# First RMSNorm of an encoder layer: where ScalarE's table load stands, how the per-token factor is spread over the partitions, and when the transposed rows leave PSUM

## The chip, the cores and the metric

The kernel runs on one core of a Trainium2 chip. That core has TensorE (PE, its weight loads shown apart as PEld), VectorE (DVE), ScalarE (ACT), GpSimd (POOL) and SyncE (SP), which only issues transfers. All of them run their own instruction streams and meet at semaphores. The metric is the device time of one execution in microseconds (us), the median of several.

## The reference

One encoder layer on 256 tokens of width 1024: an RMSNorm, a token mixer (a bidirectional state-space branch beside an attention branch, merged by gates), then a mixture of experts with 4 of 32 experts for each token, and a last RMSNorm. The change lies in the very first step:

```python
def rmsnorm(x, g):
    xf = x.astype(jnp.float32)
    y = xf * lax.rsqrt(jnp.mean(xf * xf, axis=-1, keepdims=True) + NORM_EPS)
    return y.astype(x.dtype) * g
...
x = x + token_mixer(rmsnorm(x, g_mix[l]), w_in[l], ...)
...
    proj = h @ w_in
    z, xbc, dt_f, dt_b, q, k, v, gates = jnp.split(proj, SPLITS, axis=-1)
```

Everything that the mixer does begins with `h @ w_in`, so it begins with the normed rows.

## The kernel before

Each engine's program is written out by hand, one `@block` function an engine; the order of the code is the order of the engine's queue, and `wait_ge` on named semaphores is what ties them together. No scheduler moves anything.

**The weights of the mixer** come in 36 units of 1 MB (`N_MIX`), each a slice of 256 columns of `w_in`, `w_br_attn`, `w_br_ssm` or `w_out`. SP issues them (L370) into a ring of 10 slots; from the eleventh on each load waits until TensorE has finished the unit that lay in its slot (`unit_done`). After them SP issues the experts' weights, 2 MB at a time (L362), each when TensorE is done with what lay in its place; the first wait for events of the mixer.

**The first norm.** The tokens lie on partitions in `xres` (2 tiles of 128 tokens), but TensorE wants them with the channels on partitions, in `hT` (8 blocks `k` of 128 channels by 256 tokens). So:

- PE transposes the raw rows into `bank[2]` to `bank[5]` (L432, 16 transposes).
- ACT squares each tile and sums along the row (L898, after one tiny Square at L895 that makes the function's table be loaded), and POOL makes the factor of each token out of the sums, `1/sqrt(mean + eps)`, by a multiply-add and a power (L1115, L1116). It stands in `stat[:, 0:2]`, one number a partition.
- The factor is needed along the free axis, on every partition. DVE puts it on a diagonal (`sqb`, L1152, identity times factor), PE multiplies that by a matrix of ones (L441) into `bank[7]`, and DVE copies the result to SBUF (`rB`, L1155).
- Small parameter rows (`g_mix` and others, loaded by seven transfers that ACT issues, L891 to L893) are transposed by PE as well (L436 to L439), and ACT copies them to `prmT` (L900).
- DVE makes `hT` block by block: transposed rows out of PSUM, times the channel's `g_mix` (a column of `prmT`), times `rB` (L1158). PE's `first_unit` (L450) waits for one block at a time (`hT_ready`) and does its two matmuls on it.

ACT's queue is: the constants' load (`cst`, which holds the identity), the seven loads of rows, the table load, the tiny Square, two squares of rows, the copy to `prmT`, and then ten more transfers (`b1raw`, `wdt`, `vec`, `wr` and the rest of `cst`). The tiny Square waits for GpSimd's second memset (`pool_step` 2).

Of the kernel before, what the change touches and what calls it, by code (L numbers as in the profile page):

```python
# [7 lines left out]
ALU = mybir.AluOpType  # L8
ACT = mybir.ActivationFunctionType
AXX = mybir.AxisListType.X  # L10

P = 128
# [85 lines left out]
def encoder_layer(nc, x, g_mix, w_in, conv_w, conv_b, dt_bias_f, dt_bias_b, a_log_f, a_log_b, d_skip,  # L98
                  g_ssm, q_norm_g, k_norm_g, w_br_ssm, w_br_attn, w_out, g_ffn, w_router, b_router,
                  w_mlp1, b_mlp1, w_mlp2, b_mlp2, g_final, consts, out):  # L100
    with ExitStack() as ctx:
# [15 lines left out]
        def sem(name):  # L117
            return ctx.enter_context(nc.semaphore(name))
# [96 lines left out]
        iota = cst[:, C_IOTA:C_IOTA + CAP]  # L215
        

# [9 lines left out]
        dsk_ready = sem("dsk_ready"); prm_ready = sem("prm_ready"); prm_taken = sem("prm_taken")  # L227
        xsq_ready = sem("xsq_ready"); xr_ready = sem("xr_ready"); xdiag_ready = sem("xdiag_ready"); xrB_psum = sem("xrB_psum")
        xg_ready = sem("xg_ready"); fsum_ready = sem("fsum_ready")
        hT_psum = sem("hT_psum"); hT_ready = sem("hT_ready")  # L230
        unit_taken = sem("unit_taken")
# [127 lines left out]
        def _(sp):  # L359
# [5 lines left out]
            for t in range(TT):  # L365
                sp.dma_start(xres[:, t, :], x[0, t * P:(t + 1) * P, :]).then_inc(x_in[t], 16)
            for n in range(N_MIX):
                if n >= RING_MIX:
                    sp.wait_ge(unit_done, n - RING_MIX + 1)
                sp.dma_start(k_view(mix_slot(n)), mix_src(n)).then_inc(slot_full[mix_slot(n)], 16)  # L370
# [55 lines left out]
        def _(pe):  # L426

            pe.wait_ge(first_in, 16)
            for t in range(TT):
                pe.wait_ge(x_in[t], 16)  # L430
                for k in range(KD):
                    nc.tensor.transpose(bank[2 + k // 2][:, (k % 2) * 256 + t * P:(k % 2) * 256 + (t + 1) * P],  # L432
                                        xres[:, t, k * P:(k + 1) * P], ident)
            pe.wait_ge(row_in, 16 * 6)
# [4 lines left out]
            nc.tensor.transpose(bank[6][:, N_ROWS:N_ROWS + 8], dske[:, :], ident[0:8, 0:8]).then_inc(prm_ready, 1)  # L439
            pe.wait_ge(xdiag_ready, 1)  # L440
            nc.tensor.matmul(bank[7][:, 0:SEQ], ones, sqb, start=True, stop=True).then_inc(xrB_psum, 1)  # L441

# [442 lines left out]
        def _(act):  # L885
            link = chain(act, act_step)
            act.dma_start(cst[:, 0:C_FIRST], consts[:, 0:C_FIRST]).then_inc(first_in, 16)
            for r, src in ((R_GMIX, g_mix[0].rearrange("(k p) -> k p", p=P)), (R_GSSM, g_ssm[0].rearrange("(k p) -> k p", p=P)),
                           (R_GFFN, g_ffn[0].rearrange("(k p) -> k p", p=P)), (R_CB, conv_b[0].rearrange("(k p) -> k p", p=P)),
                           (R_CW, conv_w[0].rearrange("j (k p) -> (j k) p", p=P))):  # L890
                act.dma_start(prm[r:r + src.shape[0], :], src).then_inc(row_in, 16)  # L891
            act.dma_start(dskr[:, :], d_skip[0].rearrange("(j h) -> j h", h=2)).then_inc(dsk_in, 16)
            act.dma_start(arena[0:4, 0:256], g_ffn[0].rearrange("(a c) -> a c", a=4)).then_inc(row_in, 16)  # L893
            act.wait_ge(pool_step, 2)
            nc.scalar.activation(stat[:, 22:23], stat[:, 40:41], ACT.Square)  # L895
            for t in range(TT):
                act.wait_ge(x_in[t], 16)
                nc.scalar.activation(hN[:, t, :], xres[:, t, :], ACT.Square, accum_out=stat[:, t:t + 1]).then_inc(xsq_ready, 1)  # L898
            act.wait_ge(prm_ready, 1)
            nc.scalar.activation(prmT[:, :], bank[6][:, 0:N_ROWS + 8], ACT.Copy).then_inc(prm_taken, 1)  # L900
# [19 lines left out]
            for u in range(6):  # L920
                act.wait_ge(unit_done, U_XBC + u + 1)
                if u >= 2:
                    act.wait_ge(conv_done, u - 1)
                else:
                    act.wait_ge(pool_step, 1)
                nc.scalar.activation(xp[:, u % 2, :, PAD:PAD + SEQ], bank[(U_XBC + u) % 2][:, :].rearrange("p (m l) -> p m l", m=2),
# [178 lines left out]
        def _(pool):  # L1105
            link = chain(pool, pool_step)
            link(nc.gpsimd.memset(xp, 0.0))
            nc.gpsimd.memset(stat[:, 40:64], -0.5).then_inc(pool_step, 1)
            nc.gpsimd.memset(sqacc, 0.0).then_inc(pool_step, 1)
            pool.wait_ge(pool_step, 3)  # L1110
# [30 lines left out]
        def _(dve):  # L1141
# [6 lines left out]

            dve.wait_ge(xr_ready, 1)
            dve.wait_ge(first_in, 16)  # L1150
            for t in range(TT):
                last = V.tensor_scalar(sqb[:, t * P:(t + 1) * P], ident, stat[:, t:t + 1], None, ALU.mult)  # L1152
            last.then_inc(xdiag_ready, 1)
            dve.wait_ge(xrB_psum, 1)
            link(V.tensor_copy(rB, bank[7][:, 0:SEQ]))  # L1155
            dve.wait_ge(prm_taken, 1)
            for k in range(KD):
                V.scalar_tensor_tensor(hT[:, k, :], bank[2 + k // 2][:, (k % 2) * 256:(k % 2 + 1) * 256], prmT[:, R_GMIX + k:R_GMIX + k + 1],  # L1158
                                       rB, ALU.mult, ALU.mult).then_inc(hT_ready, 1)
            V.tensor_copy(identb[:, :], ident)  # L1160
# [370 lines left out]
```

## Time and profile before

| | |
|---|---|
| median of 3 runs | 1253.64 us (1252.82 to 1254.29) |
| the profiled execution's own time | 1255.21 us |
| its span in the trace | 1253.4 us |
| PE busy | 1164.9 us, 93% of the span |
| DVE, ACT, POOL busy | 360.6, 194.8, 23.9 us |
| moved by DMA | 445 MB, 355 GB/s over the span |

The profile is of one execution. Its span is what the hardware profiler saw between the first and the last instruction; the execution's own time has a little before and after it. A busy share is an average over stages that have different limits: in the first 320 us the mixer runs, in the rest the experts, and the two differ much in how hard they use the DMA engines.

### The profile page before, as it was taken

The numbers are of one execution on the slowest core, as the hardware profiler recorded it, in microseconds if no ns is written. First come the engines' busy times: TensorE is split into PE (matmuls) and PEld (weight loads), VectorE is DVE, ScalarE is ACT, GpSimd is POOL, SyncE is SP. The second block draws the span as 40 slices with busy tenths as digits, with TensorE's granted clock in tenths as the row PEclk, the third lists the DMA queues.
The fourth block names the chain that finished last, engine by engine and source line by source line (L and its number), as shares of the span: only waits on it lengthen the run. The fifth ranks groups of instructions, "written<-read, shape, count | busy, mean of one in ns | idle before, by whom it ended". The sixth has DMA issues, their size and how long they took to land.

```text
span 1253.4 us, 17033 instructions
## 1 busy us (share of the span) xinstructions
PE 1164.9 (93%) x6721; PEld 584.3 (47%) x6721; DVE 360.6 (29%) x1018; ACT 194.8 (16%) x381; POOL 23.9 (2%) x35
## 2 busy tenths in 40 slices
PE   8999999999999999989998988989899989999996
PEld 6888888888543333433333333333333333333332
DVE  3505788221522212312221222122222212222112
ACT  2112344100401111111011000100111011010002
POOL 0001011000000000000000000000000000000000
PEclk9999999999999999999999999999999999999999
DMA  9944433436699999999999999999999999999995
GB/s 308 308 115 123 135 101 101 166 141 268 268 402 428 427 427 426 428 428 429 427 428 429 429 429 427 428 430 429 428 428 428 430 429 427 428 429 428 428 424 215
DMA packets 69555, 445.25 MB, mean 355 GB/s; under 512 B 6247, under 2 KB 43595, under 8 KB 44651
## 3 DMA queue, kind: packets, MB, share of 16 engines
q1 hardware_dynamic: 65952, 441.99, 85.8%
q10 hardware_dynamic: 3563, 2.69, 0.7%
q8 instruction: 29, 0.48, 0.2%
q14 instruction: 11, 0.09, 0.0%
HBM read 443.62 MB, written 1.05 MB: 355 GB/s over the span
## 4 chain that ended last, share of the span: by engine, by line
PE 55%; DMA 41%; ACT 2%; issue 1%; DVE 1%; ACTq 0%; POOL 0%; SPq 0%; DVEq 0%; POOLq 0%
DMA ring<-in_w_mlp_dram 41%; PE bank L726 25%; PE bank L474 14%; PE bank L477 4%; PE bank L721 3%; PE bank L708 2%; PE bank L773 1%; PE bank L450 1%; PE bank L606 1%; PE bank L596 1%; PE bank L568 1%; PE bank L636 1%; ACT arena L1059 1%; PE bank L715 0%; PE bank L697 0%
## 5 line engine op out<-in xcount | busy, mean ns | idle before, releaser
L726 PE MATMUL bank<-ring,arena 128*64 128x512 f32 x3072 | 688.4, 597 | 57.2 <-DMA ring<-in_w_mlp_dram 55.7
L726 PEld LDWEIGHTS bank<-ring,arena 128*64 128x64 f32 x3072 | 209.6, 137 | 486.7 <-issue 367.4
L1436 DVE TENSOR_TENSOR arena<-bank,b1T 128x256 f32<-128x256 f32 x128 | 53.8, 420 | 598.3 <-PE bank L773 595.9
L474 PE MATMUL bank<-hT,ring 128*128 128x256 f32 x544 | 120.8, 382 | 0.0
L474 PEld LDWEIGHTS bank<-hT,ring 128*128 128x128 f32 x544 | 104.2, 192 | 14.4
L1056 ACT ACTIVATE arena<-bank 128x512 f32<-128x512 f32 x32 | 19.1, 597 | 363.1 <-PE bank L726 363.0
L721 PE MATMUL bank<-arena 64*128 64x512 f32 x256 | 63.6, 615 | 0.8 <-ACT arena L1068 0.8
L477 PE MATMUL bank<-ring,hT 128*128 128x256 f32 x288 | 63.8, 380 | 0.0
L477 PEld LDWEIGHTS bank<-ring,hT 128*128 128x128 f32 x288 | 54.2, 190 | 7.1
L708 PEld LDWEIGHTS bank<-slotP,hb 128*128 128x128 bf16 x1488 | 45.9, 99 | 23.5 <-issue 23.5
L773 PE MATMUL bank<-cst,arena 128*128 128x128 f32 x256 | 40.5, 286 | 13.1 <-ACT arena L1056 8.4
L708 PE MATMUL bank<-slotP,hb 128*128 128x64 bf16 x1488 | 49.6, 194 | 0.0
L773 PEld LDWEIGHTS bank<-cst,arena 128*128 128x128 f32 x256 | 26.9, 140 | 45.5 <-ACT arena L1056 34.1
L1416 DVE TENSOR_SCALAR slotP<-cst,rankm 128x64 bf16<-128x64 f32 x62 | 15.5, 250 | 98.4 <-ACT arena L1052 98.4
L1063 ACT ACTIVATE arena<-arena 128x256 f32<-128x256 f32 x64 | 26.7, 417 | 83.1 <-DVE arena L1438 83.0
L1068 ACT ACTIVATE arena<-bank 128x512 f32<-128x512 f32 x32 | 19.1, 597 | 108.5 <-PE bank L726 108.5
L1052 ACT ACTIVATE arena<-bank 128x256 f32<-128x256 f32 x32 | 12.3, 384 | 140.2 <-PE bank L715 140.2
L721 PEld LDWEIGHTS bank<-arena 64*128 64x128 f32 x256 | 22.0, 186 | 22.0 <-issue 20.3
L474 PE MATMUL bank<-arena,ring 128*128 128x256 f32 x128 | 28.3, 380 | 0.5 <-ACT arena L1005 0.5
L1441 DVE SCALAR_TENSOR_TENSOR arena<-arena 128x256 f32<-128x256 f32 x64 | 27.2, 426 | 2.2
L1443 DVE TENSOR_TENSOR arena<-arena 128x256 f32<-128x256 f32 x64 | 27.2, 425 | 2.2
L474 PE MATMUL bank<-over,ring 128*128 128x256 f32 x128 | 27.8, 379 | 0.0
(226 smaller groups left out, 656.1 us busy)
## 6 DMA issues: line engine op xcount, KB each, us to landing
ring<-in_w_mlp_dram SPq DMA_DIRECT2D x190, 2048.0 KB, 32.8
ring<-in_w_in_dram SPq DMA_DIRECT2D x24, 1024.0 KB, 11.0
ring<-in_w_br_attn_dram SPq DMA_DIRECT2D x4, 1024.0 KB, 5.0
ring<-in_w_br_ssm_dram SPq DMA_DIRECT2D x4, 1024.0 KB, 5.1
ring<-in_w_out_dram SPq DMA_DIRECT2D x4, 1024.0 KB, 5.2
ring<-in_w_mlp_dram SPq DMA_DIRECT2D x4, 1024.0 KB, 34.1
xres<-in_x_dram SPq DMA_DIRECT2D x2, 512.0 KB, 4.4
cst<-shape_constants_dram ACTq DMA_DIRECT2D x1, 608.0 KB, 12.8
```

The lines of the kernel that those rows point to most:

```text
L474: last = nc.tensor.matmul(o, w[:, k, a * P:(a + 1) * P], rhs[:, k, :], start=(k == 0), stop=(k == KD - 1))
L477: last = nc.tensor.matmul(o, tokens[:, k, a * P:(a + 1) * P], w[:, k, :], start=(k == 0), stop=(k == KD - 1))
L708: last = nc.tensor.matmul(bank[b][:, k * CAP:(k + 1) * CAP], hb[part][:, t, k * P:(k + 1) * P], slotP[:, par, t, :], start=(t == 0 and par ...
L721: return nc.tensor.matmul(bank[SUMS + q][:, :], slotWT[rows, (q // 2) * P:(q // 2 + 1) * P], ysb[rows, :], start=False, stop=stop, skip_gr ...
L726: return nc.tensor.matmul(bank[b][side * CAP:(side + 1) * CAP, :], tokens, w, start=start, stop=stop, skip_group_check=True)
L773: last = nc.tensor.transpose(bank[b][:, j * P:(j + 1) * P], hs[:, b * 512 + j * P:b * 512 + (j + 1) * P], ident)
L1056: nc.scalar.activation(hs[:, 0:512].rearrange("q (i p) -> q i p", i=4), bank[0][:, :].rearrange("q (p i) -> q i p", i=4), ACT.Copy).then_i ...
L1063: nc.scalar.activation(sg.rearrange("p (i a s) -> p i a s", i=4, a=2)[:, :, h, :], ga.rearrange("p (i a s) -> p i a s", i=4, a=2)[:, :, h, ...
L1068: nc.scalar.activation(ysb, bank[2][:, :], ACT.Copy).then_inc(ys_ready, 1)
L1436: step(V.tensor_tensor(o, side(bank[b][:, :]), bias_h.to_broadcast([P, 4, CAP]), ALU.add))
L1441: step(V.scalar_tensor_tensor(u_, u_, 1.0, g_, ALU.add, ALU.mult))
L1443: V.tensor_tensor(u_, u_, s_, ALU.mult).then_inc(actT_ready, 1)
```

## The change

Five edits, all in the first norm:

- **ACT's queue.** The tiny Square, and with it the table load, stands behind the load of the constants and ahead of the loads of rows. It waits for one memset of GpSimd, and GpSimd's order of memsets is turned round so that this one is the first.
- **Two loads change queue.** `d_skip` and the second copy of `g_ffn` are issued by SP, behind the two loads of `x` and ahead of the first unit of weights.
- **The factor's spread.** DVE's diagonal and its copy `rB` are gone. PE multiplies `stat[:, t:t+1]` itself, taken as a 128x128 operand with a stride of zero along its columns, by the identity, one matmul for each of two tiles, as soon as GpSimd has the factor (`xr_ready`).
- **The copies.** While the factor is made, the raw transposed rows are copied from PSUM to `hT`: `bank[2]` and `bank[3]` by DVE, `bank[4]` and `bank[5]` by ACT, each when its last transpose is done. ACT's two copies stand ahead of its copy to `prmT`.
- **The product.** DVE's eight products read `hT` and write it in place, and take the factor out of `bank[7]`.

```diff
@@ SP
             for t in range(TT):
                 sp.dma_start(xres[:, t, :], x[0, t * P:(t + 1) * P, :]).then_inc(x_in[t], 16)
+            sp.dma_start(dskr[:, :], d_skip[0].rearrange("(j h) -> j h", h=2)).then_inc(dsk_in, 16)
+            sp.dma_start(arena[0:4, 0:256], g_ffn[0].rearrange("(a c) -> a c", a=4)).then_inc(row_in, 16)
             for n in range(N_MIX):
@@ PE
                 for k in range(KD):
-                    nc.tensor.transpose(bank[2 + k // 2][:, (k % 2) * 256 + t * P:(k % 2) * 256 + (t + 1) * P],
-                                        xres[:, t, k * P:(k + 1) * P], ident)
+                    last = nc.tensor.transpose(bank[2 + k // 2][:, (k % 2) * 256 + t * P:(k % 2) * 256 + (t + 1) * P],
+                                               xres[:, t, k * P:(k + 1) * P], ident)
+                    if t == TT - 1 and k % 2 == 1:
+                        last.then_inc(xT_psum, 1)
...
-            pe.wait_ge(xdiag_ready, 1)
-            nc.tensor.matmul(bank[7][:, 0:SEQ], ones, sqb, start=True, stop=True).then_inc(xrB_psum, 1)
+            pe.wait_ge(xr_ready, 1)
+            for t in range(TT):
+                last = nc.tensor.matmul(bank[7][:, t * P:(t + 1) * P], stat[:, t:t + 1].to_broadcast([P, P]), ident, start=True, stop=True)
+            last.then_inc(xrB_psum, 1)
@@ ACT
             act.dma_start(cst[:, 0:C_FIRST], consts[:, 0:C_FIRST]).then_inc(first_in, 16)
+            act.wait_ge(pool_step, 1)
+            nc.scalar.activation(stat[:, 22:23], stat[:, 40:41], ACT.Square)
...
-            act.dma_start(dskr[:, :], d_skip[0].rearrange("(j h) -> j h", h=2)).then_inc(dsk_in, 16)
-            act.dma_start(arena[0:4, 0:256], g_ffn[0].rearrange("(a c) -> a c", a=4)).then_inc(row_in, 16)
-            act.wait_ge(pool_step, 2)
-            nc.scalar.activation(stat[:, 22:23], stat[:, 40:41], ACT.Square)
             for t in range(TT):
                 act.wait_ge(x_in[t], 16)
                 nc.scalar.activation(hN[:, t, :], xres[:, t, :], ACT.Square, accum_out=stat[:, t:t + 1]).then_inc(xsq_ready, 1)
+            for b in range(2):
+                act.wait_ge(xT_psum, 3 + b)
+                nc.scalar.activation(hT[:, 4 + 2 * b:6 + 2 * b, :], bank[4 + b][:, :].rearrange("p (k l) -> p k l", k=2),
+                                     ACT.Copy).then_inc(xT_high, 1)
             act.wait_ge(prm_ready, 1)
@@ POOL
-            link(nc.gpsimd.memset(xp, 0.0))
             nc.gpsimd.memset(stat[:, 40:64], -0.5).then_inc(pool_step, 1)
+            nc.gpsimd.memset(xp, 0.0).then_inc(pool_step, 1)
@@ DVE
-            dve.wait_ge(xr_ready, 1)
-            dve.wait_ge(first_in, 16)
-            for t in range(TT):
-                last = V.tensor_scalar(sqb[:, t * P:(t + 1) * P], ident, stat[:, t:t + 1], None, ALU.mult)
-            last.then_inc(xdiag_ready, 1)
+            for b in range(2):
+                dve.wait_ge(xT_psum, 1 + b)
+                V.tensor_copy(hT[:, 2 * b:2 * b + 2, :], bank[2 + b][:, :].rearrange("p (k l) -> p k l", k=2)).then_inc(xT_low, 1)
+            dve.wait_ge(prm_taken, 1)
             dve.wait_ge(xrB_psum, 1)
-            link(V.tensor_copy(rB, bank[7][:, 0:SEQ]))
-            dve.wait_ge(prm_taken, 1)
+            dve.wait_ge(xT_low, 2)
             for k in range(KD):
-                V.scalar_tensor_tensor(hT[:, k, :], bank[2 + k // 2][:, (k % 2) * 256:(k % 2 + 1) * 256], prmT[:, R_GMIX + k:R_GMIX + k + 1],
-                                       rB, ALU.mult, ALU.mult).then_inc(hT_ready, 1)
+                if k == 4:
+                    dve.wait_ge(xT_high, 2)
+                V.scalar_tensor_tensor(hT[:, k, :], hT[:, k, :], prmT[:, R_GMIX + k:R_GMIX + k + 1], bank[7][:, 0:SEQ],
+                                       ALU.mult, ALU.mult).then_inc(hT_ready, 1)
```

ACT's queue from its start, before, with the semaphores that each instruction waits for:

```order
L887 DMA cst<-shape_constants_dram 128x256
L891 DMA prm<-in_g_mix_dram 8x128
L891 DMA prm<-in_g_ssm_dram 8x128
L891 DMA prm<-in_g_ffn_dram 8x128
L891 DMA prm<-in_conv_b_dram 12x128
L891 DMA prm<-in_conv_w_dram 60x128
L892 DMA dskr<-in_d_skip_dram 8x2
L893 DMA arena<-in_g_ffn_dram 4x256
L895 ACT_TABLE_LOAD
L895 ACTIVATE stat<-stat 128x1 [waits pool_step]
L898 ACTIVATE hN,stat<-xres 128x1024 [waits x_in0]
L898 ACTIVATE hN,stat<-xres 128x1024 [waits x_in1]
```

And the same queue of the changed kernel:

```order
L892 DMA cst<-shape_constants_dram 128x256
L894 ACT_TABLE_LOAD
L894 ACTIVATE stat<-stat 128x1 [waits pool_step]
L898 DMA prm<-in_g_mix_dram 8x128
L898 DMA prm<-in_g_ssm_dram 8x128
L898 DMA prm<-in_g_ffn_dram 8x128
L898 DMA prm<-in_conv_b_dram 12x128
L898 DMA prm<-in_conv_w_dram 60x128
L901 ACTIVATE hN,stat<-xres 128x1024 [waits x_in0]
L901 ACTIVATE hN,stat<-xres 128x1024 [waits x_in1]
L904 ACTIVATE hT<-bank 128x512 [waits xT_psum] x2
L907 ACTIVATE prmT<-bank 128x104 [waits prm_ready]
```

The table load has moved ahead of five loads of rows, two loads have left, and two copies stand between the squares and the copy to `prmT`.

DVE's queue from its start, before:

```order
L1146 COPY dske<-dskr 8x128 [waits dsk_in]
L1152 TENSOR_SCALAR arena<-cst,stat 128x128 [waits first_in,xr_ready]
L1152 TENSOR_SCALAR arena<-cst,stat 128x128
L1155 COPY arena<-bank 128x256 [waits xrB_psum]
L1158 SCALAR_TENSOR_TENSOR hT<-bank,prmT,arena 128x256 [waits prm_taken,dve_step]
L1158 SCALAR_TENSOR_TENSOR hT<-bank,prmT,arena 128x256 x7
```

And of the changed kernel:

```order
L1153 COPY dske<-dskr 8x128 [waits dsk_in]
L1158 COPY hT<-bank 128x512 [waits xT_psum] x2
L1165 SCALAR_TENSOR_TENSOR hT<-hT,prmT,bank 128x256 [waits xT_low,xrB_psum,prm_taken]
L1165 SCALAR_TENSOR_TENSOR hT<-hT,prmT,bank 128x256 x3
L1165 SCALAR_TENSOR_TENSOR hT<-hT,prmT,bank 128x256 [waits xT_high]
L1165 SCALAR_TENSOR_TENSOR hT<-hT,prmT,bank 128x256 x3
```

No instruction of DVE stands between the factor and the products any more; the copies ahead of them wait for transposes only.

## Rows read from the trace of the kernel before

**Rows 1.** The page's part 4: the chain that ended last, by engine.
```profile
PE 55%; DMA 41%; ACT 2%; issue 1%; DVE 1%; ACTq 0%; POOL 0%; SPq 0%; DVEq 0%; POOLq 0%
```

**Rows 2.** Windows: length, busy us (instructions) per engine, granted clock, DMA share, GB/s.
```profile
28.00:60.00 32.00, 32.00 (x165) 28.35 (x163) 18.10 (x43) 7.57 (x12) 0.00 (x0) 1.00 0.99 310
100.00:200.00 100.00, 99.18 (x508) 83.09 (x507) 75.22 (x206) 34.80 (x78) 11.08 (x15) 1.00 0.37 116
```

**Rows 3.** Waits of SP's queue: us in total, times, longest.
```profile
SPq L286 <- PE bank L726: 781.9, 184, 14.1
SPq L370 <- PE bank L474: 144.8, 18, 11.8
```

**Rows 4.** The chain that ended last, first 22 us: start us, us, what.
```profile
4.18 1.28 ACT L895
...
5.68 2.09 ACT hN L898 x4
...
8.21 0.72 POOL stat L1116
...
8.96 0.49 DVE arena L1152 x2
...
9.49 1.24 PE bank L441 x2
...
10.76 0.44 DVE arena L1155
...
11.85 9.61 PE bank L450 x32
```

**Rows 5.** Timeline, 0 to 12 us: start, us, engine, instruction; in brackets the idle time before.
```profile
0.73 0.86 SPq L366 DMA_DIRECT2D xres<-in_x_dram  x2
1.18 0.58 ACTq L891 DMA_DIRECT2D prm<-in_g_mix_dram  x1
...
1.75 0.12 POOL L1108 MEMSET stat<- 128x24 f32 x1
...
2.94 0.47 ACTq L891 DMA_DIRECT2D prm<-in_conv_w_dram  x1
...
3.84 0.32 ACTq L893 DMA_DIRECT2D arena<-in_g_ffn_dram  x1
...
4.96 3.67 PE L432 MATMUL bank<-cst,xres 128*128 128x128 f32 x16 [4.96 <-DMA cst<-shape_constants_dram]
...
8.12 0.21 DVE L1146 COPY dske<-dskr 8x128 f32<-8x128 f32 x1 [8.12 <-DMA dskr<-in_d_skip_dram]
...
8.45 0.18 PEld L436 LDWEIGHTS bank<-cst,prm 96*128 96x128 f32 x1 [0.22 <-DMA arena<-in_g_ffn_dram]
...
9.07 0.25 PE L439 MATMUL bank<-cst,dske 8*128 8x8 f32 x1
9.36 0.26 ACT L900 ACTIVATE prmT<-bank 128x104 f32<-128x104 f32 x1 [1.60 <-PE bank L439]
9.36 0.34 ACTq L901 DMA_DIRECT2D over<-in_b_mlp_dram  x1
...
11.22 3.23 DVE L1158 SCALAR_TENSOR_TENSOR hT<-bank,prmT,arena 128x256 f32<-128x256 f32 x8
```

**Rows 6.** Windows of L450 alone: length, busy us (instructions) of PE and PEld, clock, DMA.
```profile
12.50:13.00 0.50, 0.50 (x3) 0.41 (x2) 1.00 1.10 348
...
19.00:19.50 0.50, 0.50 (x4) 0.45 (x3) 1.00 1.21 312
```

**Rows 7.** The two loads of `x` (tile `xres`), from issue to landing.
```profile
DMA to landing us min/median/max: 4.0/4.4/4.9
```

**Rows 8.** DMA issues, 1.2 to 2.0 us: KB each, median us to landing.
```profile
ring<-in_w_in_dram SPq DMA_DIRECT2D x1, 1024.0 KB, 7.7
```

**Rows 9.** Line L926, a copy by ACT: ns min/median/max, first and last start.
```profile
L926 ACT ACTIVATE arena<-bank x6: 598/599/600, 21.5 to 58.3; 128x512 f32<-128x512 f32 x6
```

**Rows 10.** Line L1339, a product by DVE: the same columns.
```profile
L1339 DVE SCALAR_TENSOR_TENSOR xres<-bank,xres x4: 690/691/692, 291.0 to 313.5; 128x512 f32<-128x512 f32 x4
```

More of the change, by code:

```diff
@@ L227, in encoder_layer @@
         dsk_ready = sem("dsk_ready"); prm_ready = sem("prm_ready"); prm_taken = sem("prm_taken")
-        xsq_ready = sem("xsq_ready"); xr_ready = sem("xr_ready"); xdiag_ready = sem("xdiag_ready"); xrB_psum = sem("xrB_psum")
-        xg_ready = sem("xg_ready"); fsum_ready = sem("fsum_ready")
-        hT_psum = sem("hT_psum"); hT_ready = sem("hT_ready")
+        xsq_ready = sem("xsq_ready"); xr_ready = sem("xr_ready"); xT_psum = sem("xT_psum"); xT_low = sem("xT_low"); xT_high = sem("xT_high"); xrB_psum = sem("xrB_psum")
+        xg_ready = sem("xg_ready")
+        hT_ready = sem("hT_ready")
         unit_taken = sem("unit_taken")
@@ L924, in _ @@
                 else:
-                    act.wait_ge(pool_step, 1)
+                    act.wait_ge(pool_step, 2)
                 nc.scalar.activation(xp[:, u % 2, :, PAD:PAD + SEQ], bank[(U_XBC + u) % 2][:, :].rearrange("p (m l) -> p m l", m=2),
```

## The prediction, made before the changed kernel was run

> **What bounds the kernel now.** I read the page first, then the windows by stage, then the chain of waits and the timeline of the first 22 us. The page's chain [rows 1] splits the span between TensorE and the stream of experts' weights, and the windows say who bounds the mixer: from 28 to 60 us PE is busy all the time, from 100 to 200 us for 99.18 of 100 us, while the DMA engines are busy for 0.37 of it [rows 2]. So in the mixer an instruction that reaches PE earlier moves everything behind it. SP's waits say how this reaches the later stage: its loads of mixer weights waited 144.8 us for PE's units at L474, those of the experts' weights 781.9 us for PE's matmuls at L726 [rows 3]. The weights' stream runs as far ahead as PE's releases let it, and its start hangs on the mixer's end. I therefore let a gain at the start pass to the end one to one, and count no second gain.
>
> The start itself is a single chain [rows 4]: ACT's table load ends at 5.46, squares to 7.77, GpSimd's factor to 8.93, DVE's diagonal to 9.45, PE's product with ones from 9.49 to 10.73, DVE's copy to 11.20, the first product of DVE at 11.22 [rows 5], first unit from 11.85.
>
> A second thing is to be seen in the first unit: 32 instructions took 9.61 us [rows 4]. In the windows [rows 6] PE starts 4 of them in half a microsecond at 19 us but touches only 3 at 12.5; the same kind of instruction at 28 us comes to 165 in 32 us, 0.194 us each, small ones included [rows 2]. The first half of the first unit ran at TensorE's lower level, 1.2 GHz by its pace, although the column of the granted clock reads 1.00 throughout. At a pace like the later one (4 each half microsecond or a bit over, near 0.22 us) 32 take 7 us, so about 2.6 us were lost there.
>
> **Part by part.**
>
> *Table load.* It began at 4.18, behind the issue of the last row load (3.84 + 0.32) [rows 4, 5]. Behind the constants' load it begins at about 1.18, where the first row load was issued, since the memset that the tiny Square waits for takes 0.12 us [rows 5] and GpSimd now does it first. The load takes 1.28 us. So ACT is ready at 2.7 and waits for `x`: issued at 0.73 and, 0.43 later, 1.16, landed after 4.0 and 4.9 us [rows 5, 7], that is at 4.7 and 6.1. One square with its read takes half of 2.09, 1.05 us [rows 4]. The first ends at 5.8, the second starts at 6.1 and ends near 7.2. Before: 7.77. The squares gain **0.5 us**, no more, because `x` is late next. GpSimd's part follows unchanged, 1.16 us (7.77 to 8.93) [rows 4]: factor at 8.4.
>
> *What PE does by then.* The transposes run from 4.96 to 8.63 [rows 5] and nothing in the change moves them. The parameter rows' transposes began at 8.45, after 0.22 us of waiting for the second `g_ffn` load [rows 5], which was issued at 3.84. It and `d_skip` (landed at 8.12) now go behind `x` on SP's queue and land with it, before 7. The other rows' last load, `conv_w`, was issued at 2.94 [rows 5]. If ACT goes on issuing while the table is loaded, these five are where they were, and PE starts at between 8.23 and 8.45. I think that it does: the issue of `b1raw` and the copy to `prmT` both start at 9.36 [rows 5], so an issue doesn't wait for the activation ahead of it. No row shows an issue behind a table load, though. If it waits, the rows are 1.3 us late (a rival, below). So the last small transpose starts at 8.85 to 9.07 instead of 9.07, and the spread of the factor comes 0.2 to 0.25 behind it, at 9.1 to 9.3; the factor (8.4) is there already. What was hidden behind DVE's diagonal, PE's own queue, is now the later one: of the 0.53 us from 8.93 to 9.45 and the 0.5 of the squares, only 0.2 to 0.4 are kept here (9.49 before).
>
> *The spread.* Two matmuls of 128 columns, two passes each, take the place of one of 256 with two passes (1.24 us) [rows 4]. By the transposes, 16 passes of 128 columns in 3.67 us [rows 5], a pass comes every 0.22 us and the last takes some 0.2 longer to end: 4 passes are 1.1 us. Whether a stationary operand with zero stride loads as fast as another no row shows; the columns to be loaded are as many. Bounds: 0.9 us (4 times 0.22) and, if each pass waits for its own load as well, 1.8 (twice 4 times 0.22). I take 1.1, the transposes' kind of work. Ends at 10.2 to 10.4.
>
> *rB's copy* (0.44) [rows 4] goes: the products read the bank. They read one operand from PSUM before and after, so I leave them at their 3.23 us for eight [rows 5].
>
> *The copies.* The first banks' last transposes are 5/8 and 3/4 through the second tile's, so DVE copies from about 7.4, twice 0.69 us by a product of that size out of PSUM [rows 10], done by 8.8. It is idle until 10.3: hidden by 1.5 us. ACT copies two banks at 0.6 each [rows 9], from 8.2 and 8.8, done at 9.4; then `prmT` 0.26 [rows 5]: 9.7, where it ended at 9.62. That is 0.6 us ahead of the spread's end; if that cover were gone the products would wait for it. ACT's ten later transfers start 0.1 later and nobody waits for them at that time.
>
> *SP's queue.* Two small issues of about 0.35 us push the first unit of weights from 1.64 to 2.35. It landed after 7.7 us [rows 8], at 9.3, and so lands at 10.0; PE wants it 0.63 behind the first product (11.22 to 11.85), at about 11.0. Hidden by 0.9 us.
>
> *Sum.* First product at 10.2 to 10.45 instead of 11.22: 0.75 to 1.0 us earlier. I take 0.85, and the clock decides how much is kept. If it rises as long after PE's restart as before, all of it; if it rose at a fixed time, work moved forward would run at half pace and half would be kept, 0.4. I take 0.8. Against the profiled execution's 1255.21 this gives 1254.4; that execution is 1.57 above the median of the runs, 1253.64, against which it gives **1252.8 us**, 0.06% less. From no change a measurement here tells about 0.2%, 2.5 us; its three runs alone lie 1.5 apart. So I expect a real gain that can't be told.
>
> **The rivals.**
>
> *The rows come late and the norm gets slower.* ACT's sequencer holds the five issues until the table is loaded. Then `conv_w` is issued at 4.3. Loads of ACT's queue took 4.6 us to land (`g_ffn`, 3.84 to 8.45 [rows 5]): it lands at 8.9, PE's small transposes start 0.45 late, the spread ends at 10.8, and 0.4 us of gain is left. It turns into a loss when the rows land after 9.35, the point at which first product is again at 11.22. Behind the weights' descriptors a load took 7.7 us [rows 8]; at that price they land at 12.0 and the norm is 2.6 us slower: 1256.2. For it: the rows are issued later beside SP's first units. Against: the overlap at 9.36 [rows 5].
>
> The Trainium skill (ScalarE: Activation LUTs, What ACT_TABLE_LOAD costs) gives a switch of table as about 1.28 us for the load and about 1.38 for a drain, 2.66 in all. The trace has the 1.28, and the squares start 1.5 us behind the load's start [rows 4], with the tiny Square between: no drain of that length shows. As an estimate by that page, held issues would be 2.7 late, the rows would land at 10.2, and the norm would be about 0.9 us slower, still inside what can't be told.
>
> *The clock rises sooner.* Up to 2.6 us are to be had in the first unit if PE, with a shorter pause between the spread and the first unit (0.6 instead of 1.1 us), is at 2.4 GHz when it starts. With the 0.85: 1250.2. For it: PE's pauses between 4.96 and the unit get shorter. Against: 3.67 us of transposes without a pause left it at the lower level. The Trainium skill (TensorE: Matmul & The Clock Gate, What's actually happening) says that the point at which the clock is released isn't tied to the kernel's start and moves from run to run. By that rule the mean gain is the shift of PE's start, and single runs scatter by more than it.
>
> *Nothing arrives at the end.* The stream of weights absorbs it: 1253.6. Against it are the waits [rows 3].
>
> **How the numbers follow.** Forecast, 0.4 to 1.1 us of gain: 0.62. Rows late: 0.15, most of it between a gain of 0.4 and a loss of 1, one in five of it beyond 2.5 us. Clock sooner: 0.10, of which 0.07 beyond 2.5 us. Nothing arrives: 0.13. Faster by over 0.2%: 0.07; slower by over 0.2%: 0.03; the rest, 0.90, within. The range goes from 1251.2 (half of the clock's rival, or the forecast with a run's scatter) to 1254.4 (rows late by the middle price, or none of it with that scatter); what lies outside is under 2 in 10.
>
> **What would show it.** The table load at about 1.2, row loads of ACT issued beside it (right) or from 2.5 (rival); squares ending near 7.2, factor near 8.4; spread from 9.1 to 9.3, four passes in 1.1 us; first product of DVE at 10.3, first unit at 11.0; ACT's copy to `prmT` ended before the spread; the unit's 32 instructions in about 9.6 us. I am wrong if DVE's first product waits for `prmT` or the rows, if PE waits for the first unit's weights, or if the unit takes some 7 us.

## The result: 0.23% faster, three times what was forecast

The changed kernel takes 1251.41 us (median of 20 runs, which lie from 1250.09 to 1254.35), the kernel before 1253.84 us (median of 20, 1252.82 to 1258.96). The ratio of the runs is **0.9977, 95% interval 0.9968 to 0.9986**: 1.8 to 4.0 us less. Forecast were 0.8 us less, and that it could not be told from no change; the interval tells it. The median lies inside the range that the prediction gave, 1251.2 to 1254.4, near its lower end. On a second chip the same kernel gave 0.9979 (0.9964 to 0.9995).

The page's chain by engine shows nothing of this, but that ACT's share fell from 2% to 1% and PE's rose from 55% to 56% [rows 1]:

```profile
PE 56%; DMA 41%; ACT 1%; issue 1%; DVE 1%; SPq 0%; POOL 0%; ACTq 0%; DVEq 0%
```

The chain of the first 22 us after the change (start us, us, what), to be held against [rows 4]:

```profile
5.09 3.67 PE bank L433 x16
8.77 0.16 PE bank L439
8.93 0.33 PE bank L441 x2
...
9.32 0.66 PE bank L445 x4
...
10.06 0.49 DVE hT L1165
...
10.69 7.14 PE bank L455 x32
17.83 20.72 PE bank L479 x96
```

Before, the chain ran through ACT's table load, the squares, GpSimd and DVE. Now it runs through PE's own transposes from the moment the constants land. DVE's first product starts at 10.06 instead of 11.22. And the same 32 instructions of the first unit take 7.14 us instead of 9.61: another 2.5 us, which were not in the forecast's sum.

The timeline of the changed kernel, 0 to 12 us (start, us, engine, instruction), against [rows 5]:

```profile
1.18 1.28 ACT L894 ACT_TABLE_LOAD   x1 [1.18 <-PEq L1525]
1.25 0.55 ACTq L898 DMA_DIRECT2D prm<-in_g_mix_dram  x1
...
2.35 29.16 SPq L371 DMA_DIRECT2D ring<-in_w_in_dram  x9
...
2.82 0.54 ACTq L898 DMA_DIRECT2D prm<-in_conv_w_dram  x1
4.89 1.06 ACT L901 ACTIVATE hN<-xres 128x1024 f32<-128x1024 f32 x1 [2.21 <-DMA xres<-in_x_dram]
...
6.26 1.06 ACT L901 ACTIVATE hN<-xres 128x1024 f32<-128x1024 f32 x1 [0.22 <-DMA xres<-in_x_dram]
6.47 0.21 DVE L1153 COPY dske<-dskr 8x128 f32<-8x128 f32 x1 [6.47 <-DMA dskr<-in_d_skip_dram]
...
7.52 1.29 DVE L1158 COPY hT<-bank 128x512 f32<-128x512 f32 x2 [0.84 <-PE bank L433]
...
7.86 0.71 POOL L1123 TENSOR_TENSOR stat<-stat 128x2 f32<-128x2 f32 x1
8.35 0.23 PEld L439 LDWEIGHTS bank<-cst,prm 96*128 96x128 f32 x1
...
9.25 0.71 PE L445 MATMUL bank<-cst,stat 128*128 128x128 f32 x4
9.36 0.26 ACT L907 ACTIVATE prmT<-bank 128x104 f32<-128x104 f32 x1
```

To be seen: the row loads are issued at 1.25 while the table is being loaded; both squares wait for `x`; `d_skip` lands before 6.5 instead of 8.12, and the small transposes' weights are loaded at 8.35 with no idle time noted ahead of them, where there were 0.22 us [rows 5]. The four passes of the spread take 0.71 us: not the 1.1 of the slow pace but the fast one. So TensorE's clock had risen before 9.25 us.

Two windows of L455 alone (columns as in [rows 6]), at the start of the unit and later, show no difference any more:

```profile
11.00:11.50 0.50, 0.50 (x4) 0.45 (x3) 1.00 1.09 344
...
16.50:17.00 0.50, 0.50 (x4) 0.45 (x3) 1.00 1.15 299
```

### The profile page after: what moved, and what is told of

It is laid out like the page before. It is cut to its first block, busy times and chain, and to the rows that moved or that the text cites. A ratio compares the mean times of both kernels' runs of the same rounds, so it can differ in the third digit from the quotient of the medians.

```text
span 1252.1 us, 17037 instructions
## 1 busy us (share of the span) xinstructions
PE 1164.8 (93%) x6723; PEld 584.3 (47%) x6723; DVE 360.7 (29%) x1017; ACT 196.0 (16%) x383; POOL 24.0 (2%) x35
## 4 chain that ended last, share of the span: by engine, by line
PE 56%; DMA 41%; ACT 1%; issue 1%; DVE 1%; SPq 0%; POOL 0%; ACTq 0%; DVEq 0%
DMA ring<-in_w_mlp_dram 41%; PE bank L731 25%; PE bank L479 14%; PE bank L482 4%; PE bank L726 3%; PE bank L713 2%; PE bank L778 1%; PE bank L611 1%; PE bank L601 1%; PE bank L455 1%; PE bank L573 1%; PE bank L641 1%; ACT arena L1066 1%; PE bank L720 1%; PE bank L702 0%
## 5 line engine op out<-in xcount | busy, mean ns | idle before, releaser
L726 PE MATMUL bank<-arena 64*128 64x512 f32 x256 | 63.6, 615 | 0.8 <-ACT arena L1075 0.8
L726 PEld LDWEIGHTS bank<-arena 64*128 64x128 f32 x256 | 22.0, 186 | 22.0 <-issue 20.3
```

What stands on the lines that cost most here:

```text
L726: return nc.tensor.matmul(bank[SUMS + q][:, :], slotWT[rows, (q // 2) * P:(q // 2 + 1) * P], ysb[rows, :], start=False, stop=stop, skip_gr ...
```

## The experiments

Questions: what of the gain is the shorter chain and what is the clock; whether the clock's rise owes anything to the change or was luck in one profile; and what each part is worth. "Unit" below is the time of the first unit's 32 instructions in the profiled execution, "product" the start of DVE's first product.

### The clock without the chain

`e1_fill_pauses`, the kernel before with

```diff
+            for _ in range(1):
+                nc.tensor.transpose(bank[1][:, 0:P], xres[:, 0, 0:P], ident)
             pe.wait_ge(row_in, 16 * 6)
...
+            for _ in range(1):
+                nc.tensor.transpose(bank[1][:, 0:P], xres[:, 0, 0:P], ident)
             pe.wait_ge(xdiag_ready, 1)
             nc.tensor.matmul(bank[7][:, 0:SEQ], ones, sqb, start=True, stop=True).then_inc(xrB_psum, 1)
+            for _ in range(4):
+                nc.tensor.transpose(bank[1][:, 0:P], xres[:, 0, 0:P], ident)
```

> The kernel before, with six more 128x128 transposes of PE into a bank that nobody has read or written yet: one ahead of the small transposes, one ahead of the product with ones, four behind it. They lie in pauses of PE (0.22, 0.2 and 1.1 us), so the chain of the norm stays as it was and the first product of DVE at 11.2 us. Theory of the clock (PE's pauses decide whether it is at 2.4 GHz when the first unit starts; the changed kernel's first unit took 7.1 us instead of 9.6): a part of the executions has a first unit near 7.1 us, and the median is 1 to 2.6 us below the kernel before. Rival, the shorter chain alone: within 0.3 us of the kernel before. Rival, chance alone (the clock's state at that time owes nothing to PE's pauses): the same as the second, within 0.3 us.

Measured: ratio 0.9976 (0.9962 to 0.9990), from work that computes nothing. The product started at 11.32, as late as in the kernel before, and the unit took 7.14. Its timeline:

```profile
8.70 0.18 PEld L438 LDWEIGHTS bank<-cst,prm 96*128 96x128 f32 x1 [0.23 <-DMA arena<-in_g_ffn_dram]
...
9.76 1.06 PE L445 MATMUL bank<-arena,cst 128*128 128x256 f32 x2
...
11.32 3.23 DVE L1164 SCALAR_TENSOR_TENSOR hT<-bank,prmT,arena 128x256 f32<-128x256 f32 x8
...
11.95 7.14 PE L456 MATMUL bank<-hT,ring 128*128 128x256 f32 x32 [0.54 <-DVE hT L1164]
```

The wait for the rows was still there, 0.23 us ahead of a weight load at the slow pace (0.18 us). The product with ones took 1.06 us, between the 1.22 of the slow pace and the 0.70 of the fast one: the clock rose inside it.

`e8_fill_again`, the same kernel once more:

> The kernel before with all three pauses filled by six transposes, a second time. By the theory of the clock: first unit 7.1 us, the chain unchanged (first product 11.2 to 11.4 us), ratio 0.997 to 0.9985. If the first such run was chance: 9.6 us and a ratio near 1.

Measured: 0.9981 (0.9968 to 0.9994), unit 7.14, product 11.01 (the product with ones was at the fast pace here, 0.60 us). Neither of the two intervals holds 1, and each was taken on a chip of its own. Here PE's weights waited longer for the rows:

```profile
9.12 0.14 PEld L438 LDWEIGHTS bank<-cst,prm 96*128 96x128 f32 x1 [0.52 <-DMA arena<-in_g_ffn_dram]
```

The load ahead of this wait took 0.23 us, the slow pace, and this one 0.14, where the same load takes 0.18 at the slow pace: whether the clock rose before the wait or in it, the trace doesn't say.

`e7_fill_two`, the two short pauses alone:

> The kernel before, with one transpose more ahead of the small transposes and one ahead of the product with ones; the pause of 1.1 us ahead of the first unit stays. If the short pauses are what holds the release up: first unit 7.1 us, product with ones in 0.7 us, and the ratio to the kernel before about 0.998. If the long pause is: 9.6 us and a ratio of 0.999 to 1.001.

Measured: 0.9991 (0.9975 to 1.0006), unit 7.15, product with ones 0.69 us. In this profile the long pause of 1.13 us ahead of the unit didn't undo the rise; the ratio excludes neither the 0.998 nor no change.

`e2_before_warm`, the kernel before with PE at work early:

```diff
+            pe.wait_ge(warm_in, 1)
+            for _ in range(4):
+                nc.tensor.matmul(bank[1][:, 0:SEQ], rB[:, 0:P], rB, start=True, stop=True)
             pe.wait_ge(first_in, 16)
```

> The kernel before, with four matmuls of 256 columns from about 1.1 us until the constants land at 5.0 us, on a tile that GpSimd fills with ones first, into an unused bank. Theory of the clock: it rises in or before the transposes, these take nearer 1.8 than 3.67 us, and the first unit takes 7.1 us in nearly every execution. The chain of the norm (table load, squares, factor) is as before, so 2.6 us faster than the kernel before, 1251.2. Rival, the shorter chain alone: no change, 1253.8. If the clock falls again in the pause ahead of the first unit, no change either, but with fast transposes.

Measured: 0.9985 (0.9970 to 1.0001), 1.9 us less where 2.6 were expected, and no change isn't excluded. The timeline of its one profile:

```profile
5.09 2.23 PE L436 MATMUL bank<-cst,xres 128*128 128x128 f32 x16 [0.22 <-DMA cst<-shape_constants_dram]
...
9.15 0.27 PE L440 MATMUL bank<-cst,prm 96*128 96x96 f32 x1 [1.83 <-DVE dske L1151]
...
11.57 8.83 PE L454 MATMUL bank<-hT,ring 128*128 128x256 f32 x32 [1.13 <-DVE hT L1163]
```

The transposes were fast (2.23 us for 16) and so was the product with ones (0.70). PE had stood 1.83 us for the rows, though, and stood another 1.13 ahead of the unit, and when the unit started the clock had fallen again (window with all engines, columns as in [rows 2]):

```profile
11.50:12.00 0.50, 0.43 (x1) 0.46 (x2) 0.50 (x2) 0.00 (x0) 0.00 (x0) 0.57 1.10 348
```

The unit took 8.83, 1.7 us more than the 7.14 of a fast one.

### The changed kernel, its pauses and its parts

`e3_after_pause`: the wait for the factor moved ahead of the small transposes.

> The changed kernel, with PE waiting for the factor ahead of the small transposes instead of behind them: a pause of 0.2 to 0.3 us comes back into PE's work between 5 and 10 us, and the chain gets 0.2 to 0.3 us longer. Theory of the clock: the first unit starts at 1.2 GHz much more often, so 1 to 2.5 us slower than the changed kernel, 1252.5 to 1254. Theory of the chain alone: 0.25 us slower, 1251.7.

Measured: 0.9973 (0.9955 to 0.9992), unit 7.15. It doesn't test what it should. The first weights of the small transposes did wait 0.33 us for the factor, until 8.54, but their load then took 0.14 us: the clock was up already, and PE's matmuls had no gap, as the large transposes ended at 8.56.

`e5_after_two_pauses`, the changed kernel with two waits put back into PE's program:

```diff
+            pe.wait_ge(xT_low, 2)
             pe.wait_ge(row_in, 16 * 6)
...
             pe.wait_ge(xr_ready, 1)
+            pe.wait_ge(prm_taken, 1)
```

> The changed kernel with two pauses put back into PE's work: ahead of the small transposes PE waits until DVE has copied its two banks (8.8 us), and ahead of the factor's spread until ACT has copied the parameters. All instructions are the same. The chain gets about 1.0 us longer, first product at 11.0 to 11.2 us, as late as in the kernel before. Theory of the clock: PE's work has pauses as in the kernel before, so the first unit starts at 1.2 GHz mostly, and the time is that of the kernel before, ratio 0.999 to 1.001; 2 to 3 us slower than the changed kernel. Theory of the chain alone: 1 us slower than the changed kernel. If the release is mere chance: also 1 us slower.

Measured: 0.9982 (0.9970 to 0.9994), median 1253.56 where the changed kernel had 1251.62 in the same session, but with intervals of the ratios that overlap: as a time, inconclusive. The chain got 0.6 to 0.9 us longer, not 1.0 (product 10.64). Unit 8.83: here, too, the clock was up at the spread (0.68 us) and fell in the unit. Windows of that unit alone, 0.5 us each:

```profile
11.50:12.00 0.50, 0.50 (x4) 0.42 (x4) 1.00 1.12 354
12.00:12.50 0.50, 0.50 (x3) 0.41 (x2) 0.51 1.08 342
...
15.00:15.50 0.50, 0.50 (x3) 0.41 (x2) 0.57 1.13 227
15.50:16.00 0.50, 0.50 (x4) 0.45 (x3) 1.00 1.16 299
```

This time the column of the granted clock shows 0.5, the 1.2 GHz level, because there is a fall to record.

`a1_table_back` (the tiny Square and the table load behind the five row loads again):

> The changed kernel with the tiny Square, and the table load with it, behind the five loads of rows again; the other two loads stay on SP's queue. The rows are issued by 3.4 us, the table is loaded from 3.4 to 4.7 us, and x lands at 4.7: the squares start at 4.8 and the first product of DVE at 9.8 to 10.1 us, as in the changed kernel. So the place of the table load alone would be worth nothing once the two loads have left ACT's queue. Rival: the table load is what brings the 0.5 us of the squares, and they start at 5.3 or later.

Measured, one execution: 1251.39 us, product 10.07, unit 7.14.

```profile
3.25 1.28 ACT L898 ACT_TABLE_LOAD   x1 [3.25 <-issue]
...
4.65 1.04 ACT L901 ACTIVATE hN<-xres 128x1024 f32<-128x1024 f32 x1
...
6.48 1.06 ACT L901 ACTIVATE hN<-xres 128x1024 f32<-128x1024 f32 x1 [0.70 <-DMA xres<-in_x_dram]
```

The second square waits 0.70 us for `x` all the same, and the product comes within the 9.77 to 10.16 of the changed kernel's three profiles (below): once the two loads have left ACT's queue, this profile shows no gain from the table load's place.

`a2_diag_back` (DVE's diagonal and the product with ones for the spread):

> The changed kernel with DVE's diagonal and PE's product with ones in place of the product with the zero-stride operand; copies and products stay. The factor is there at 8.5 to 8.6, DVE is done with its copies at 8.7 to 8.8, the diagonal takes 0.5: spread from 9.2 to 9.3, where PE's queue let it start at 9.0 to 9.25 in the changed kernel. First product 0.1 to 0.3 us later, 9.9 to 10.3; by the part's own price in the kernel before, 0.5 us later.

Measured, one execution: 1252.90 us, product 9.99, unit 7.14; the spread at 9.20, 0.17 us after PE was free, for 0.70 us. The zero-stride operand buys 0.2 us or less.

`a3_copies_back` (products out of PSUM, `rB` copied first):

> The changed kernel without the copies to hT: the products read the transposed rows from PSUM and the factor from rB, which DVE copies out of the bank first, as in the kernel before. Only that copy, 0.42 us, is added to the chain: first product at 10.5 us. Both theories: 0.4 us slower than the changed kernel. Theory of the clock adds: PE's pause ahead of the first unit grows from 0.7 to 1.15 us, and where the clock falls again in it, a further 1 us is lost.

Measured: 0.9977 (0.9960 to 0.9994), as the changed kernel beside it. The spread ended at 9.64, the copy of `rB` took 0.42, the product came at 10.13; unit 7.14 behind a pause of 1.13 us.

`a4_loads_back` (`d_skip` and the second `g_ffn` on ACT's queue again):

> The changed kernel with the loads of d_skip and of the second g_ffn back on ACT's queue, behind the five rows, so issued at 3.4 to 4.1 us; the table load stays ahead. They land at 8.0 to 8.4 us as in the kernel before, PE's small transposes start 0.1 to 0.2 us later (8.45 to 8.6), and the first product at 10.0 to 10.3 us. A short pause of PE ahead of the small transposes comes back; by the theory of the clock its first unit is slower than 7.1 us in more of the executions, which one look can only show if it happens.

Measured, one execution: 1254.31 us, and this is the part that matters:

```profile
8.43 0.21 DVE L1153 COPY dske<-dskr 8x128 f32<-8x128 f32 x1 [8.43 <-DMA dskr<-in_d_skip_dram]
8.57 1.27 DVE L1158 COPY hT<-bank 128x512 f32<-128x512 f32 x2
8.76 0.18 PEld L437 LDWEIGHTS bank<-cst,prm 96*128 96x128 f32 x1 [0.57 <-DMA arena<-in_g_ffn_dram]
8.79 0.39 PE L437 MATMUL bank<-cst,prm 96*128 96x96 f32 x1 [0.20 <-DMA arena<-in_g_ffn_dram]
...
9.55 1.22 PE L443 MATMUL bank<-cst,stat 128*128 128x128 f32 x4
...
10.87 3.22 DVE L1165 SCALAR_TENSOR_TENSOR hT<-hT,prmT,bank 128x256 f32<-128x256 f32 x8 [1.03 <-PE bank L443]
```

PE waits for the rows again (its weights 0.57 us), the spread runs at the slow pace (1.22 us), the product is 0.9 us later than in the mean of the changed kernel's three profiles (10.0, below), and the unit took 9.70.

### In which share of the executions

`r_after`, the changed kernel in the session of `e5`, `e6` and `a3`:

> The changed kernel once more, as the neighbour of the three below on one chip, and a second profile of it. Theory of the clock: first product at 10.1 us, and the first unit either at 7.1 us (PE at 2.4 GHz) or between that and 9.6, as the clock falls in that execution; ratio to the kernel before near 0.998. Rival, that the release in the first profile was the rule for this kernel: 7.1 again.

Measured: 0.9979 (0.9964 to 0.9995), product 9.77, unit 7.14.

`r_before` to `r_before4`, the kernel before, and `r_after2`, the changed kernel, one execution each:

> The kernel before once more, for a second profile of it. Theory of the clock (the pauses of PE in the norm keep it at 1.2 GHz into the first unit): the first unit takes between 8.8 and 9.7 us again, and the product with ones is at the slow pace, 1.2 us. Theory of chance: 7.1 or 9.6 us, as it falls.

> The kernel before, third profile. If its release is late in most executions: first unit 8.8 to 9.7 us. If the shares of the two kernels are equal: 7.1 us in most.

> The kernel before, fourth profile. As for the third: 8.8 to 9.7 us if late releases are its rule, 7.1 if they are not.

> The kernel before, fifth profile. As for the third: 8.8 to 9.7 us if late releases are its rule, 7.1 if they are not.

> The changed kernel, third profile. 7.1 us if its release is early in nearly all executions; 9.6 us in about every second one if the shares of the two kernels are equal.

Measured, with the first profiles of both. The third column is PEld's idle time ahead of the weights of the first small transpose:

| profile | product at | wait for rows | unit us |
|---|---|---|---|
| before, first | 11.22 | 0.22 | 9.61 |
| `r_before` | 10.67 | 0.17 | 7.15 |
| `r_before2` | 11.39 | 0.60 | 9.96 |
| `r_before3` | 11.59 | 0.69 | 9.70 |
| `r_before4` | 11.23 | 0.38 | 9.62 |
| changed, first | 10.06 | none | 7.14 |
| `r_after` | 9.77 | none | 7.14 |
| `r_after2` | 10.16 | 0.33 | 7.14 |

The row of the longest wait, and that of the changed kernel's profile that waited (timelines of the weight loads):

```profile
9.07 0.18 PEld L436 LDWEIGHTS bank<-cst,prm 96*128 96x128 f32 x1 [0.69 <-DMA arena<-in_g_ffn_dram]
```

```profile
8.72 0.14 PEld L439 LDWEIGHTS bank<-cst,prm 96*128 96x128 f32 x1 [0.33 <-DMA prm<-in_conv_w_dram]
```

In `r_after2` that load takes 0.14 us and not 0.18 to 0.23: the clock was up before the wait (its transposes took 3.55 us, not 3.67). Four of five profiles of the kernel before have a slow unit, none of three of the changed one.

The variants widen this by the place of the two loads. Where SP issues them (the changed kernel three times, `a1`, `a2`, `a3`, `e3`), all seven profiles have a unit of 7.14 or 7.15 us. Where ACT issues them and PE's pauses aren't filled (the kernel before five times, `a4`), five of six have one of 9.6 to 10.0.

Whether the wait for the rows is what does it is less clear. Among these thirteen every slow unit has a wait of 0.22 us or more at the slow level, and no fast one has more than 0.17. But with the pauses filled, `e1` waited 0.23 at the slow level and `e8` 0.52, and both had a fast unit. So the traces tie a late rise to the idle time of PE before the unit, and not to a length of this one wait: a border near 0.2 us would be drawn after the fact, and `e1` lies on its wrong side.

### A version that should beat both

`e4_after_warm`, the changed kernel with the early matmuls of `e2`:

> The changed kernel with the same four early matmuls. Theory of the clock: the transposes and the first unit run at 2.4 GHz in nearly every execution. The factor, at 8.6 us, is then the later one at the spread; that starts at 8.6 and not 9.25 and takes 0.7 us, so the first unit starts some 0.6 us earlier and takes 7.1: 1.5 us under the changed kernel's median, 1249.9, and less scatter. Theory of the chain alone: at most 0.6 us faster than the changed kernel.

Measured: 0.9969 (0.9954 to 0.9984). Transposes 2.30 us, product 9.51, unit 7.15.

`e6_warm_and_fill`, the same with five more transposes ahead of the small ones and four behind the spread:

> The changed kernel with four early matmuls of 256 columns from 1.1 us on, five more transposes into an unused bank ahead of the small transposes and four behind the spread, so that PE has hardly a pause from 1.1 us to the end of the first unit. Theory of the clock: PE at 2.4 GHz from the transposes on in every execution; first product at 9.5 to 9.8, first unit 7.1 us, ratio to the kernel before 0.9965 to 0.9975, at most 1.5 us under the changed kernel, whose first unit is slow in a part of its executions only. Theory of the chain alone: 0.5 us under the changed kernel.

Measured: 0.9967 (0.9952 to 0.9982), median 1251.18 against the changed kernel's 1251.62 in the same session. Product 9.33, unit 7.14:

```profile
8.52 0.71 PE L451 MATMUL bank<-cst,stat 128*128 128x128 f32 x4
...
9.33 3.22 DVE L1174 SCALAR_TENSOR_TENSOR hT<-hT,prmT,bank 128x256 f32<-128x256 f32 x8 [1.40 <-PE bank L451]
```

Both beat the kernel before. Against the changed kernel's mean of 10.0 the product comes 0.5 and 0.7 us earlier, and the times can't tell it.

## Why the prediction was wrong

**The chain: right, a little short.** Table load at 1.18 (forecast 1.18), the row loads issued beside it (forecast so, against the rival), squares ended at 7.4 (7.2), factor at 8.57 (8.4), spread from 9.25 (9.1 to 9.3), ACT's copy to `prmT` ended before the spread did, nobody waited for the first unit's weights. The first product came at 10.06 in this profile and at 10.0 in the mean of three, the old one's mean over five is 11.22: 1.2 us, where 0.75 to 1.0 was given. The difference is the spread at 0.71 us, which I had priced by the transposes of the slow level.

**The step that failed: "I take 0.8", which rests on "if it rises as long after PE's restart as before".** The sum treated the clock's rise as something that follows the first unit's start, and the change as something that only shifts that start. In the kernel before it came inside the unit in four of five profiles (near 17 us in the first) and before the product with ones in the fifth; in all three of the changed kernel it came before the spread. The term for the clock was put at nothing, and it measured 2.5 us where a profile with a slow unit is held against one with a fast one, 2.1 us in the mean of five against three. The rival "the clock rises sooner" had this effect and its price, 2.6 us, at a chance of 0.10. It named the pause ahead of the first unit; `a3`, `e7` and `r_before` had that pause at its old length, 1.13 us, and units of 7.14 or 7.15. Only where other pauses stood before it (`e2`, `e5`) did the clock fall again. Its argument against, that 3.67 us of transposes left the clock low, held for one profile: in `r_after2` the same 16 took 3.55 and in `a3` 3.49, so the clock rose in them. The 0.22 us of waiting for `g_ffn` [rows 5] I had valued at its own length.

**"Faster by over 0.2%: 0.07" and "a real gain that can't be told" failed with it.** Measured are 0.23%; the interval of 0.14% to 0.32% holds the border of 0.2% but not zero. The range held the median only by its lower end, 1251.2, which was given to half of the clock's rival or to a run's scatter. Half of that rival's 2.6 us below the forecast of 1252.8 is 1251.5; the 1251.2 fits the scatter of 1.6 us. That the median lies inside says nothing for the mechanism of the forecast. At the start the gain is larger still. The chain's 1.2 and the clock's 2.1 us make 3.3 on average: the transposes at L459 (L464 in the changed kernel) begin at 41.7 us in the mean of the five profiles before and at 38.4 in the mean of the three after.

**"A gain at the start passes to the end one to one": right as to queues, wrong as to the clock.** The way of the lead, by the same eight profiles (`b1` is the first of the experts' parameters that PE transposes; the ranks, behind the mixer, give each token its slot at an expert; a scatter sums an expert's output into its tokens):

| start of | before | changed | lead |
|---|---|---|---|
| `b1` transposes (L459, L464) | 41.7 | 38.4 | 3.3 |
| ranks (L685, L690) | 318.1 | 313.4 | 4.7 |
| first scatter (L721, L726) | 371.1 | 368.3 | 2.8 |

The lead changes where no queue can take it: the clock falls for a while at more places, and in some executions longer than in others. The same eight profiles, one by one, in us:

| profile | execution | `b1` to ranks | ranks to first scatter |
|---|---|---|---|
| before, first | 1255.21 | 276.7 | 51.1 |
| `r_before` | 1252.09 | 275.0 | 54.4 |
| `r_before2` | 1258.39 | 276.8 | 54.3 |
| `r_before3` | 1258.58 | 276.7 | 54.3 |
| `r_before4` | 1254.98 | 276.8 | 51.0 |
| changed, first | 1253.93 | 275.0 | 55.8 |
| `r_after` | 1251.62 | 275.0 | 54.4 |
| `r_after2` | 1253.01 | 275.0 | 54.4 |

Each stage takes one of a few values. The first is 1.7 us longer in the four profiles with a slow first unit, and these four show one more fall of the clock, from 60 to 70 us (behind the small matmuls of `dt`) or, in `r_before2`, from 40 to 50. In the second the clock falls around the `b_mlp2` matmuls in all eight: the granted clock from 340 to 350 us is 0.83 in the two profiles that took 51 us and 0.58 to 0.69 in the others. The first profile of the changed kernel has another fall in the gather. Its timeline, behind that of the kernel before (PE):

```profile
320.08 3.98 PE L697 MATMUL bank<-arena,xres 128*128 128x64 f32 x32 [0.43 <-DVE arena L1369]
```

```profile
314.79 5.95 PE L702 MATMUL bank<-arena,xres 128*128 128x64 f32 x32 [0.43 <-DVE arena L1376]
```

So the 1.9 us lost from the lead between 320 and 370 us need no effect of the change. In six profiles the ranks began at the same time, 313.5 or 313.6 us, and the stage behind them took 55.8 (changed, first), 54.4 (`r_after2`), 54.3 (`a2`, `e3`), 52.6 (`a1`) and 51.0 (`a3`), with the same instructions: 4.8 us of scatter. Whether its mean differs between the two kernels stays open. From the first to the last scatter it is 873.1 to 874.0 us in all eight, so the weights' stream absorbed nothing, and that rival was wrong.

**Rows late, slower:** refuted for the table load; an issue doesn't wait for it.

**What each part is worth.** The two loads' move to SP's queue carries most: undone alone it costs 0.9 us of chain and brought back the slow unit (one profile). The copies are worth 0.4 us, the zero-stride spread 0.2 or less, the table load's place nothing that one profile shows beside the others. Shown is that filling PE's pauses with idle work, with an unchanged chain, gives about as large a gain (0.9976 and 0.9981) as the change does, and that the slow unit goes with the two loads on ACT's queue (five profiles of six, against none of seven). How the idle time of PE holds the clock back, and that the change's gain beyond the 1.2 us is the clock alone, isn't shown apart.

## What to carry to other kernels

Ahead of the first dense matmuls, don't value a wait of TensorE at its length alone; ask what it goes with in the clock. Here five of six profiles in which PE's pauses weren't filled and the last small loads were issued behind the others on ACT's queue lost 2.5 us in the first unit, behind waits of only 0.2 to 0.7 us. So look at the pace of identical instructions at the start (the large matmuls of the first unit at about 0.43 against 0.22 us), and at which small load stands last in a queue. And take more than one profile before pricing a stretch in which that pace changes: one execution showed one of two outcomes.

## What the runs showed of the hardware

- The column of the granted clock reads 1.00 at the start whatever the level is: in the kernel before at a pace of half, in `e5` at 12 us 0.51 at the same pace. In these traces it can be trusted only behind the first recorded change; ahead of it the pace of like instructions tells.
- The 16 large transposes took 3.67 us at the low level and 2.23 to 2.33 when four matmuls had gone before them, ending in the fast pace.
- An ACT table load of 1.28 us didn't hold back any of the five DMA issues behind it (the first came 0.07 us after its start, the last at 2.82, where it was at 2.94 before). The Trainium skill (ScalarE: Activation LUTs, What ACT_TABLE_LOAD costs) adds a drain of about 1.38 us; the tiny Square started 1.30 us after the load's start in the changed kernel, so none shows here.
- TensorE's level fell at places without a pause, as behind the 32-column matmuls of `dt`, in three of the five profiles of the kernel before and in none of the changed kernel's three. In the first of them the granted clock reads 0.50 from 62 to 64 us with PE busy throughout (windows, columns as in [rows 2]):

```profile
62.00:64.00 2.00, 2.00 (x6) 1.64 (x6) 1.62 (x5) 0.63 (x1) 0.00 (x0) 0.50 0.48 168
```
